# Up projections of the first feed-forward by Strassen's scheme, in an eight-core encoder kernel on Trainium2

### What does this kernel compute?

```python
h = h + mla_conv_mixer(rms_norm(h, g), ...)      # layer 0, even
hn = rms_norm(h, ffn_norm_g[0])                  # (528, 1024)
h = h + (silu(hn @ w1) * (hn @ w3)) @ w2         # w1, w3: 1024 x 2816, w2: 2816 x 1024
...                                              # layer 1: grouped attention, feed-forward
```

### What was edited?

Chunks 0 to 3 stay as they were ("plain": 8 pieces). The other 18 chunks are taken in 9 pairs, and gate and up of a pair are two groups: 18 groups. A group is a 2 x 2 block problem: two feature chunks by two halves of the contraction (4 blocks of 128 each), times two halves of the contraction by two halves of the tokens. In the Winograd form it takes 7 block products of 4 x 3 = 12 matmuls. The weight sums S1 and S3 are made by POOL, S2 and S4 by DVE, from the raw pieces and in place; S1 goes to `line`, a buffer outside the raw slots. ACT rounds and DVE splits three slots of 1024 and one of 512 columns a group; POOL no longer splits weights in this stage. The sums of activations are made once, during the plain steps, from x scaled by gain and by the normalising row. The seven products go to seven PSUM banks, and one ACT copy and four DVE additions put them together. Silu, the multiplication, the rounding and the split of u are done once a pair, on 1056 columns. x for the plain steps moves to buffers of its own, and is rounded as soon as each h chunk is added.

```diff
...
+PLAIN = 4
+PAIRS = (FC - PLAIN) // 2
+GROUPS = 2 * PAIRS
...
-    pieces += [("up0", w, f) for f in range(FC) for w in range(2)]
+    pieces += [("up0", w, f) for f in range(PLAIN) for w in range(2)]
+    pieces += [("up0", w, PLAIN + 2 * p + i) for p in range(PAIRS) for w in range(2) for i in range(2)]
...
+        x0_hi, x0_lo = over("x0_hi", [KC, LEN], F32R, "U", 8 * LEN), over("x0_lo", [KC, LEN], F32R, "U", 26 * LEN)
...
+        LAST_OF_SLOT = (2, 6, 7, 4)
+        A_DONE, D_DONE, B_DONE, C_DONE = 1, 2, 3, 4
+        S1_MADE, S3_MADE, S2_MADE, S4_MADE = 1, 2, 1, 2
+        C11_MADE, V_MADE, C12_MADE, C22_MADE = 1, 2, 3, 4
+        BANK_M1, BANK_M6, BANK_M2, BANK_M3, BANK_M4, BANK_M5, BANK_M7 = range(7)
+        def fast_pieces(g):
+            first = N_FAST + 2 * g
+            return first, first + 1
+        def fast_slot(slot):
+            size = 512 if slot == 3 else SLOT
+            return hi_ring[:, slot * SLOT:slot * SLOT + size], lo_ring[:, slot * SLOT:slot * SLOT + size]
+        def fast_raw(g, slot):
+            if slot == 3:
+                return line[:, 0:512]
+            return raw_of(fast_pieces(g)[1 if slot == 2 else 0])
...
+                elif n >= RAW and is_fast(n - RAW):
+                    g, i = divmod(n - RAW - N_FAST, 2)
+                    sp.wait_ge(fast_split, 4 * g + (C_DONE if i else B_DONE))
...
+            def fast_product(bank, slot, half, xh, xl):
+                hi, lo = fast_slot(slot)
+                for k in range(4):
+                    at = slice(512 * half + k * P, 512 * half + (k + 1) * P)
+                    last = product(PS[:, bank, 0:HALF], hi[:, at], lo[:, at], xh[:, k, :], xl[:, k, :], k == 0, k == 3)
+                last.then_inc(fast_used, 1)
+            pe.wait_ge(xop_split, 12)
+            for g in range(GROUPS):
+                pe.wait_ge(fast_split, 4 * g + A_DONE)
+                if g:
+                    pe.wait_ge(c_added, 4 * (g - 1) + C11_MADE)
+                else:
+                    pe.wait_ge(up_drained, 2 * PLAIN - 1)
+                fast_product(BANK_M1, 0, 0, b1_hi, b1_lo)
+                if g == 0:
+                    pe.wait_ge(up_drained, 2 * PLAIN)
+                fast_product(BANK_M2, 0, 1, b2_hi[:, 0], b2_lo[:, 0])
+                pe.wait_ge(fast_split, 4 * g + B_DONE)
+                fast_product(BANK_M6, 1, 0, t_hi[:, 1], t_lo[:, 1])
+                if g:
+                    pe.wait_ge(c_added, 4 * (g - 1) + C22_MADE)
+                fast_product(BANK_M5, 3, 0, t_hi[:, 0], t_lo[:, 0])
+                pe.wait_ge(fast_split, 4 * g + C_DONE)
+                fast_product(BANK_M7, 2, 0, t_hi[:, 2], t_lo[:, 2])
+                fast_product(BANK_M3, 1, 1, b2_hi[:, 1], b2_lo[:, 1])
+                fast_product(BANK_M4, 2, 1, t_hi[:, 3], t_lo[:, 3])
...
+            def scale_x(k):
+                if k >= 2:
+                    act.wait_ge(xop_split, 3 * (k - 1))
+                for i in range(2):
+                    A.activation(tmp_x[:, k % 2, 2 * i:2 * i + 2, :], halves(h[:, k + 4 * i, :]), ACT.Copy, scale=gain(G_FFN0 + k + 4 * i)).then_inc(scaled, 1)
+            def round_operands(k):
+                act.wait_ge(xn_made, 2 * k + 2)
+                A.activation(b1_hi[:, k, :], tmp_x[:, k % 2, 0, :], ACT.Copy).then_inc(xop_rounded, 1)
+                A.activation(b2_hi[:, :, k, :], tmp_x[:, k % 2, 2:4, :], ACT.Copy).then_inc(xop_rounded, 1)
+                act.wait_ge(t_made, 4 * k + 4)
+                A.activation(t_hi[:, :, k, :], tmp_t[:, k % 2, :, :], ACT.Copy).then_inc(xop_rounded, 1)
+            def round_fast(g, slot):
+                if g:
+                    act.wait_ge(fast_used, 7 * (g - 1) + LAST_OF_SLOT[slot])
+                else:
+                    act.wait_ge(w_used, UP0_DONE[4 + slot])
+                if slot == 0:
+                    _, semaphore, count = raw_slot(fast_pieces(g)[0])
+                    act.wait_ge(semaphore, count)
+                elif slot == 1:
+                    act.wait_ge(fast_summed2, 2 * g + S4_MADE)
+                else:
+                    act.wait_ge(fast_summed, 2 * g + (S3_MADE if slot == 2 else S1_MADE))
+                A.activation(fast_slot(slot)[0], fast_raw(g, slot), ACT.Copy).then_inc(fast_rounded, 1)
...
+            def copy_m1(g):
+                act.wait_ge(fast_used, 7 * g + 1)
+                if g:
+                    act.wait_ge(c_added, 4 * (g - 1) + C11_MADE)
+                else:
+                    act.wait_ge(silued, PLAIN)
+                A.activation(parts[:, 3, :], PS[:, BANK_M1, 0:HALF], ACT.Copy).then_inc(m1_copied, 1)
+            def silu_pair(p):
+                act.wait_ge(c_added, 4 * (2 * p) + C22_MADE)
+                A.activation(gc[:, :, :], gc[:, :, :], ACT.Silu).then_inc(silued, 1)
+            def round_u_pair(p):
+                act.wait_ge(u_ready, PLAIN + p + 1)
+                A.activation(u_hi[:, PLAIN + 2 * p:PLAIN + 2 * p + 2, :], uc[:, :, :], ACT.Copy).then_inc(u_rounded, 1)
+            for g in range(GROUPS):
+                p, w = divmod(g, 2)
+                round_fast(g, 2)
+                copy_m1(g)
+                if w:
+                    silu_pair(p)
+                if g + 1 < GROUPS:
+                    round_fast(g + 1, 0)
+                else:
+                    round_piece(N_DOWN)
+                if g and not w:
+                    round_u_pair(p - 1)
+                if g + 1 < GROUPS:
+                    round_fast(g + 1, 3)
+                    round_fast(g + 1, 1)
+                else:
+                    round_piece(N_DOWN + 1)
+            round_piece(N_DOWN + 2)
+            round_u_pair(PAIRS - 1)
...
+            def scale_tokens(k):
+                pool.wait_ge(rows_used, ROWS_F)
+                for i in range(2):
+                    pool.wait_ge(scaled, 2 * k + i + 1)
+                    chunk = tmp_x[:, k % 2, 2 * i:2 * i + 2, :]
+                    G.tensor_tensor(chunk, chunk, halves(row[:, :]), ALU.mult).then_inc(xn_made, 1)
+            def sum_first(g):
+                first, second = (raw_of(n) for n in fast_pieces(g))
+                for n in fast_pieces(g):
+                    _, semaphore, count = raw_slot(n)
+                    pool.wait_ge(semaphore, count)
+                if g:
+                    pool.wait_ge(fast_summed2, 2 * (g - 1) + S2_MADE)
+                    pool.wait_ge(fast_split, 4 * (g - 1) + D_DONE)
+                for i in range(2):
+                    at = slice(256 * i, 256 * (i + 1))
+                    done = G.tensor_tensor(line[:, at], second[:, 256 * i:256 * (i + 1)], second[:, 512 + 256 * i:512 + 256 * (i + 1)], ALU.add)
+                done.then_inc(fast_summed, 1)
+                pool.wait_ge(fast_summed, 2 * g + S1_MADE)
+                for i in range(2):
+                    at = slice(256 * i, 256 * (i + 1))
+                    done = G.tensor_tensor(second[:, at], first[:, at], second[:, at], ALU.subtract)
+                done.then_inc(fast_summed, 1)
...
+            def make_sums(k):
+                dve.wait_ge(xn_made, 2 * k + 2)
+                b11, b12, b21, b22 = (tmp_x[:, k % 2, i, :] for i in range(4))
+                t1, t2, t3, t4 = (tmp_t[:, k % 2, i, :] for i in range(4))
+                V.tensor_tensor(t1, b12, b11, ALU.subtract).then_inc(t_made, 1)
+                V.tensor_tensor(t3, b22, b12, ALU.subtract).then_inc(t_made, 1)
+                dve.wait_ge(t_made, 4 * k + 1)
+                V.tensor_tensor(t2, b22, t1, ALU.subtract).then_inc(t_made, 1)
+                dve.wait_ge(t_made, 4 * k + 3)
+                V.tensor_tensor(t4, b21, t2, ALU.subtract).then_inc(t_made, 1)
+            def split_operands(k):
+                for i, (lo, hi, src) in enumerate(((b1_lo[:, k, :], b1_hi[:, k, :], tmp_x[:, k % 2, 0, :]),
+                                                   (b2_lo[:, :, k, :], b2_hi[:, :, k, :], tmp_x[:, k % 2, 2:4, :]),
+                                                   (t_lo[:, :, k, :], t_hi[:, :, k, :], tmp_t[:, k % 2, :, :]))):
+                    dve.wait_ge(xop_rounded, 3 * k + i + 1)
+                    V.tensor_tensor(lo, src, hi.bitcast(F32), ALU.subtract).then_inc(xop_split, 1)
+            def sum_s2(g):
+                a11 = raw_of(fast_pieces(g)[0])[:, 0:512]
+                dve.wait_ge(fast_summed, 2 * g + S3_MADE)
+                dve.wait_ge(fast_split, 4 * g + A_DONE)
+                V.tensor_tensor(a11, line[:, 0:512], a11, ALU.subtract).then_inc(fast_summed2, 1)
+            def sum_s4(g):
+                first = raw_of(fast_pieces(g)[0])
+                dve.wait_ge(fast_summed2, 2 * g + S2_MADE)
+                V.tensor_tensor(first[:, 512:SLOT], first[:, 512:SLOT], first[:, 0:512], ALU.subtract).then_inc(fast_summed2, 1)
+            def split_fast(g, slot):
+                dve.wait_ge(fast_rounded, 4 * g + (A_DONE, B_DONE, C_DONE, D_DONE)[slot])
+                hi, lo = fast_slot(slot)
```

(140 more changed lines are left out.)

23 lines of the change are left out of this document (13 added, 10 removed).

### What does the profiler show before the change?

The page is one execution under the profiler, slowest core; times in us unless marked ns, Lnnn a source line. Parts: engine busy times, 40 slices in busy tenths (PEclk is TensorE's granted clock), DMA queues, the critical chain, the costliest instruction groups (busy, mean ns, idle before and its releaser), DMA issues.

```text
span 864.7 us, 14921 instructions; the slowest of 8 cores (859.2 to 864.7 us)
## 1 busy us (share of the span) xinstructions
PE 836.1 (97%) x6302; PEld 802.2 (93%) x6302; DVE 394.8 (46%) x670; ACT 354.4 (41%) x549; POOL 342.0 (40%) x268
## 2 busy tenths in 40 slices
PE   7999999799999999999999999999999998899998
PEld 6999999789899999999999999999999988778886
DVE  3543475767726431222222122101132487589897
ACT  5541331545533332332233233222222465578885
POOL 2743465643325334444443444344474344130000
PEclk8998999999999999999999999999999999999999
DMA  7522212300013223233233223234333151889995
GB/s 236 164 82 74 74 55 68 98 25 1 2 30 117 82 90 85 87 98 99 76 96 98 81 91 92 86 106 130 97 88 102 49 171 49 269 277 326 340 316 198
DMA packets 29261, 101.77 MB, mean 118 GB/s; under 512 B 3362, under 2 KB 3618, under 8 KB 29090
## 3 DMA queue, kind: packets, MB, share of 16 engines
q1 hardware_dynamic: 28656, 99.46, 37.0%
q10 hardware_dynamic: 540, 1.37, 0.5%
HBM read 100.29 MB, written 0.52 MB: 117 GB/s over the span
## 4 chain that ended last, share of the span: by engine, by line
PE 71%; DVE 6%; ACT 3%; issue 2%; POOL 1%; DVEq 0%; ACTq 0%
PE PS L434 23%; PE PS L436 23%; PE PS L435 23%; POOL lo_ring L1485 1%; DVE stat L1797 1%; PE PS L731 0%; ACT probs L1216 0%; DVE q_lo L1727 0%; PE PS L582 0%; DVE stat L1798 0%; DVE x_lo L1588 0%; DVE lo_ring L1600 0%; DVE stat L1999 0%; ACT hi_ring L1093 0%; PE PS L1048 0%
## 5 line engine op out<-in xcount | busy, mean ns | idle before, releaser
L434 PE MATMUL PS<-x_hi,lo_ring 128*128 128x264 f32 x992 | 286.8, 289 | 5.6 <-DVE x_lo L1588 3.0
L1093 ACT ACTIVATE hi_ring<-raw_ring 128x1024 fp32r<-128x1024 f32 (+1 forms) x136 | 141.0, 1041 | 361.1 <-PE PS L436 357.5
L1479 POOL TENSOR_TENSOR lo_ring<-raw_ring,hi_ring 128x1024 fp32r<-128x1024 f32 (+1 forms) x77 | 187.0, 2429 | 255.8 <-ACT hi_ring L1093 255.8
L436 PE MATMUL PS<-x_hi,hi_ring 128*128 128x264 f32 x992 | 283.6, 286 | 0.0
L435 PE MATMUL PS<-x_lo,hi_ring 128*128 128x264 f32 x992 | 283.2, 285 | 0.0
L434 PEld LDWEIGHTS PS<-x_hi,lo_ring 128*128 128x128 f32 x992 | 188.2, 190 | 8.1 <-DVE x_lo L1588 5.1
L435 PEld LDWEIGHTS PS<-x_lo,hi_ring 128*128 128x128 f32 x992 | 189.1, 191 | 0.1
L436 PEld LDWEIGHTS PS<-x_hi,hi_ring 128*128 128x128 f32 x992 | 188.8, 190 | 0.0
L1485 POOL TENSOR_TENSOR lo_ring<-raw_ring,hi_ring 128x256 fp32r<-128x256 f32 (+1 forms) x116 | 91.8, 823 | 75.6 <-ACT hi_ring L1093 75.6
L435 PE MATMUL PS<-u_lo,hi_ring 128*128 128x264 f32 x352 | 100.2, 285 | 0.0
L436 PE MATMUL PS<-u_hi,hi_ring 128*128 128x264 f32 x352 | 99.9, 284 | 0.0
(11 more groups left out here) (286 smaller groups left out, 1524.6 us busy)
## 6 DMA issues: line engine op xcount, KB each, us to landing
raw_ring<-in_weights SPq DMA_DIRECT2D x126, 512.0 KB, 3.7
late_hi<-in_weights SPq DMA_DIRECT2D x24, 512.0 KB, 9.3
late_lo<-in_weights SPq DMA_DIRECT2D x24, 512.0 KB, 10.2
raw_ring<-in_weights SPq DMA_DIRECT2D x12, 384.0 KB, 3.3
hT<-in_hT SPq DMA_DIRECT2D x8, 264.0 KB, 8.8
key_table<-in_key_rope ACTq DMA_DIRECT2D x1, 1060.0 KB
y<-y_out SPq DMA_DIRECT2D x2, 256.0 KB, 2.0
line<-in_line_rope SPq DMA_DIRECT2D x1, 264.0 KB, 10.9
```

The source lines that it names most:

```text
L434: T.matmul(out, a_lo, b_hi, start=first, stop=False)
L436: return T.matmul(out, a_hi, b_hi, start=False, stop=last)
L1093: A.activation(parts_of(n)[0], raw_of(n), ACT.Copy).then_inc(w_rounded, 1)
L1479: G.tensor_tensor(parts_of(n)[1], raw_of(n), parts_of(n)[0].bitcast(F32), ALU.subtract).then_inc(w_split, 1)
```

### How fast was the old version?

| | |
|---|---|
| three timed runs | 865.8, 867.51, 904.22 us; median 867.51 |
| the profiled execution | 866.68 us; span of its slowest core 864.7 us (all cores 859.2 to 864.7) |
| mean granted TensorE clock of that core | 0.984 |
| PE busy, whole span | 836.1 us, 97%, 6302 matmuls |
| DVE busy | 394.8 us, 46% |
| ACT busy | 354.4 us, 41% |
| POOL busy | 342.0 us, 40% |
| first and last drain of an up-projection piece | 305.8 and 549.8 us |
| chain that ended last | PE 71%, DVE 6%, ACT 3%, issue 2%, POOL 1% |

### What did the forecast say?

The prediction took TensorE as the old limit and VectorE as the limit of the new groups. From 867.5 us it took 11 for the groups, added 3 for the change of scheme and took 1 for earlier rounding: 858 us, between 843 and 876.

### Did it help?

The changed kernel takes 859.69 us in the median, the kernel before 866.22 us beside it. The table is of the profiled execution.

A forecast was written before the change was run, and what follows sets the result against it.

The forecast's parts named there:

- What bounds the kernel: In the old up projections TensorE is the limit, 0.1208 us a matmul; if it stayed so, 26 us would come back.
- The pace of a group: In the 18 groups VectorE sets the pace at 11.0 us each against 10.15 of TensorE, giving back 11 us.
- GpSimd's hold on it: In each group some 40% of GpSimd's 3.3 us falls on VectorE, adding 1.3 us to its 9.6.
- The median of 2.9 us: VectorE's all-SBUF additions of 528 columns, 0.70 us at best, took 2.9 in the median, waiting out a GpSimd operation.
- The change of scheme and the operands: Between plain steps and groups, ring slots turning over costs about 3 us; operand sums in plain steps fit beside TensorE.
- The earlier rounding of x: At the start, rounding x earlier may take away part of the 3 us wait for it, say 1 us.
- The sum: Over the whole kernel: 867.5 - 11 + 3 - 1, about 858 us.
- The strongest way to slower: In the groups GpSimd and VectorE exclude each other fully: 12.9 us a group, 893 us; slower by over 2% had 0.12.

### Why the time came out inside the range, with two terms of the sum wrong

**The main cause of the outcome.** Seven products for eight removed 216 matmuls, worth 26.1 us, and the kernel gained 6.5 us (ratio 0.9927, 0.9913 to 0.9941). About 17 of the 26 us were lost in one place: where the sums of activations are made, beside the eight weight pieces that keep the old scheme (the plain steps). TensorE stood 13.2 us there for two late weight splits, and that stretch had a granted clock of 0.63 to 0.84, some 3.9 us more. With three quarters of that work left out the kernel took 865.69 us beside 881.42 for the changed one, 15.7 us less, on another chip. With all the work kept and only ScalarE's order changed it took 874.05: 7.4 us are the order of a ring of waits through ScalarE, GpSimd and VectorE, and the other 8.4 us went only with the work itself. The groups of seven products lost 7.2 us more, by core 4's trace.

**What bounds the kernel: right.** The prediction took TensorE as the limit of the old up projections, at 0.1208 us a matmul, and 26 us as the most that the scheme can give. 6302 - 6086 matmuls and the idle-free stretches before the change (414 in 50 us) bear this out.

**The pace of a group: mis-sized.** The prediction counted VectorE at 9.6 us a group, added 1.3 us for GpSimd's hold on it and some waits, and made VectorE the limit at 11.0 us, which would give back 11 us. Measured on TensorE was 10.57 us, with 10.15 the least that its 84 matmuls take, so the groups gave back 26.1 - 7.2 = 18.9 us. VectorE's own count was good: its lines between 366 and 535 us sum to about 158 us in 16 groups, 9.9 us each, GpSimd's hold included. The term for that hold was the wrong one, 40% of GpSimd's 3.3 us, a share that no row gave. With GpSimd's sums cut to 16 columns VectorE's operations became 0.3 to 0.4 us a group shorter, not 1.3. The hold goes both ways, and here GpSimd paid: its 256-column operations of one weight sum took 0.73 us at best and 1.30 us in the mean, and no engine is seen waiting for them. The median of 2.9 us that the prediction started from belongs to one short VectorE operation meeting one GpSimd operation of 2.4 to 2.5 us; GpSimd's in the groups are in pieces of 256 columns. What still makes a group 0.4 us longer than its matmuls are in the main waits for VectorE's splits (5.3 us of weight loads over the groups, of 7.2 us); whether they would go with GpSimd's sums is not shown, since the chip of that run granted TensorE a clock of 0.86 to 0.96 in the groups, at which kernels with whole sums had no such waits either. VectorE was not the limit: in the same stretch it stood 21.3 us waiting for ScalarE's rounding.

The Trainium skill, in "SBUF — State Buffer" under "Who interferes with whom", says that a VectorE instruction with two SBUF inputs contends with a GpSimd instruction that reads SBUF, and that their shared port pair is an exclusive lock. The traces agree: a VectorE split of 528 columns (0.70 us) took 2.47 us when it met a GpSimd split of 2.39, and VectorE's additions with one input in PSUM stayed at 0.69 us throughout the groups.

**The change of scheme and the operands: the step that failed.** The prediction said that the operand sums in the plain steps fit beside TensorE, and put 3 us on the change of scheme. It named no row for either, and did not walk the order. Every engine works in program order; ScalarE had the rounding of the next weight piece behind the rounding of the activation sums, this behind VectorE's making of the sums, these behind GpSimd's multiplication by the norm row, and that behind GpSimd's split of the weight piece before. One turn took 12.24 us, a step of TensorE 5.8 us. The first wait appears only ahead of the eighth and last plain step, towards the end of the second such turn, when the ring of weight slots is used up; with the wait for the first group's first split behind it and the lower clock, the loss was 17 us instead of 3.

**Lower clock: not in the sum.** On core 4 the granted clock of the 10 us slices was 1.00 from 280 to 330 us, and 0.68, 0.84 and 0.63 in the three slices with the two gaps of 5.3 and 7.9 us. In these TensorE ran part of its time at the lower level, 1.2 GHz, after it had stood still, and it was back at 1.00, 2.4 GHz, in the slice behind. The Trainium skill, in "TensorE: Matmul & The Clock Gate" under "What's actually happening", says that an idle array falls to half the clock and that activity releases it; the trace agrees.

**The earlier rounding of x: right in kind.** The prediction allowed 1 us out of a wait of 3 us. That 3 us is the sum over the whole span; at this place the matmuls waited 0.9 us and the weight loads 1.9 us. They went to 0.2 and 0.4 us, and in the first 51.4 us from the first output-projection addition on core 4 ran 424 matmuls in place of 410, 1.7 us.

**The sum.** 11 us of gain less 3 was forecast, plus 1, which is 9; in core 4's trace it was 19 less 17, plus 1.7. That both came to a few microseconds is luck: an error of 8 us on the groups and one of 14 us on the change of scheme went opposite ways.

**The strongest way to slower** was full exclusion of VectorE and GpSimd at 12.9 us a group. It did not happen, 10.57. On a later chip, where the kernel before took 878.88 us, the change did come out slower, 881.42 us (ratio 1.0036, 1.001 to 1.0062). Its trace shows the same two waits, and in the groups a granted clock of 0.87 on four of the cores, where the other four had 0.98 and ran some 60 matmuls, 7 us, more. Why those cores were granted less than in the kernel before (0.92 against 0.96 over whole runs) stays open.

### What carries over to other kernels?

When work moves to helper engines that have idle time, add up busy times for each stage, but then write down one turn of the helpers in program order with their durations, from one use of a buffer to the next. If the turn is longer than the bounding engine's step, the saving is lost there, however idle each helper looks, and it shows only when the stock of buffers is used up. One-off preparation beside a short stage deserves as much care as the long loop behind it: here 4 blocks of preparation cost 17 us and 18 groups cost 7. Where VectorE and GpSimd both read SBUF, short GpSimd operations with slack behind them are the cheaper choice by these traces: in the groups, with 256 columns, VectorE lost 0.3 to 0.4 us in 10.6, and beside splits of 1024 columns single VectorE operations of 0.70 us took 2.47. No run tried the groups with long ones.

### What was not expected of the hardware?

- VectorE and GpSimd, when both worked back to back, took turns: VectorE's 264-column sums took 0.42 us alone and 2.64, 1.55 and 1.55 us beside a GpSimd split and two multiplications, and the split in turn took 3.48 us in place of 2.39.
- With the gaps of TensorE gone (three quarters of the operands' making left out), the granted clock on the later chip was 0.81 on one core between 360 and 370 us in a stretch without any wait (76 matmuls in 10 us), where the changed kernel beside it, which had just stood still, had 0.99. With only ScalarE's order changed it was 0.81 there as well, some 15 us behind that kernel's own gap of 6.2 us. Part of what a removed wait gives may be taken back in this way; how much, these runs do not separate.
- In one trace of the changed kernel four cores had a granted clock of 0.87 over 174 us of groups without any wait, and the other four, at the same work, 0.98.
